# The load of one second-layer weight block, issued behind the attention's output rows instead of behind the second norm's turning

## The chip, the cores and the metric

The kernel runs on all eight cores of one Trainium2 chip. Each core has a tensor engine (PE), a vector engine (VectorE, DVE in the profile), a scalar engine (ScalarE, ACT), GpSimd (POOL) and SyncE (SP), and 16 DMA engines that bring data from memory into the on-chip buffers. The metric is the time of one execution on the device, in microseconds, taken on the slowest core. The cores do not talk to one another: each computes 64 of the 512 output rows from its own copies of the inputs.

## The reference

A trunk of two layers over 512 tokens of width 1024, in float32.

```
mod = silu(c) @ ada_w[layer] + ada_b[layer];  shift, scale, gate = split(mod)
h = rms_norm(x, ln_g[layer]) * (1 + scale) + shift
# layer 0: block-sparse attention (8 heads of 64) and an mLSTM memory (4 heads of 128)
#   side by side from one projection of h, joined, times w_out[0]
# layer 1:
u, v, z = split(h @ w_in[1]);  u = gelu(u);  v = layer_norm(gelu(v)) * ln_g + ln_b
sg = lower-triangular 128x128 mixing of v per channel group, plus bias
y = (u * sg * silu(z)) @ w_out[1]
x = x + gate * y            # after either layer
```

## The kernel before

Each core holds a window of 512 tokens that ends with its own 128 and gives out 64 rows of them. Weights stream in as blocks of 1 MB, 128 partitions by 2048 numbers. There are 32 such halves (HALVES): 0 to 11 of layer 0's input projection, 12 to 15 of its output projection (y0a, y0b), 16 to 19 of the columns v of layer 1 (cv0, cv1), 20 to 23 of u (cu), 24 to 27 of z (cz), 28 to 31 of the last projection (y1). Besides them come the blocks of ada_w, from which shift, scale and gate are made.

Halves 0 to 19 are split: ScalarE copies a block's rounded part to w_hi (split_hi, line 872, counted at line 831), VectorE subtracts to get w_lo, and PE makes three products of the parts at line 565. Halves 20 to 31 are plain: PE multiplies the block as it lies (paired, line 591), 8 products to a half.

The order of the work is one list, written out by hand in plan(), lines 74 to 103. Every engine walks the whole list (walk, line 346) and does what it has an entry for, in that order. SyncE issues the block loads of the list (STREAM) into the five slots of raw; a load waits until the block five places before it has been used (lines 358 to 377). Three plain halves (EARLY, lines 55 and 227) don't go through raw. ScalarE's queue brings them into buffers that the attention has left: half 20 into act, half 21 into the space vals_probs, which held the memory's values and then the turned probabilities of heads 4 to 7 (pt_b), half 24 into pt_a. Each has a list entry "early", which on ScalarE calls early_load (line 1013) and does nothing on other engines. PE waits for half 21 in paired (line 582), at ("gemm", 21, 0).

Around the change the list goes: "pv" 2 and 3, the attention's last products (attended, line 748); "split" 15; "y" 2 to 4, in which ScalarE copies two rows of the attention's output to y_hi once VectorE has emptied their products (y_high, line 999); the output projection, "gemm" 13 to 15; "x1", the second norm's statistics; "ada" 6 and 7, layer 1's gate, which PE sums from four blocks of ada_w (line 779), between them "mod" 5, the last of shift and scale; "h1t" 0 and 1, in which PE turns the normalised rows (line 761); the splits 17 to 19 and the products of layer 1. GpSimd loads the layer norm's gain and bias, two rows repeated over all partitions, behind the last turned probabilities (load_ln, line 462).

Of the kernel before, what the change touches and what calls it, by code (L numbers as in the profile page):

```python
# [73 lines left out]
def plan():  # L74

    return [("stats",), ("rstd",), ("fold",), ("part", 0, 0), ("pre", 0, 0), ("part", 0, 1), ("xn", 0, 2),
            ("pre", 0, 1), ("premod", 0), ("h", 0, 2), ("xn", 2, 4), ("pre", 1, 0), ("pre", 1, 1), ("xn", 4, 6),
            ("gpart", 0, 0), ("premod", 1), ("pre", 2, 0), ("pre", 2, 1), ("h", 2, 4), ("premod", 2),
            ("pre", 3, 0), ("pre", 3, 1), ("gpart", 0, 1), ("h", 4, 6), ("part", 1, 0), ("part", 1, 1),
            ("premod", 3), ("gpart", 1, 0), ("xn", 6, 8), ("h", 6, 8), ("split", 2), ("gpart", 1, 1), ("split", 3),  # L80
            ("conv", 0), ("gemm", 2, 0), ("split", 4), ("mv", 0), ("split", 5), ("split", 6), ("gemm", 3, 0),
            ("mv", 1), ("conv", 1), ("gemm", 4, 0), ("split", 7), ("gemm", 5, 0), ("gemm", 6, 0), ("ada", 0),
            ("conv", 2), ("gemm", 6, 1), ("gemm", 6, 2), ("conv", 3), ("xc",), ("gemm", 6, 3), ("ada", 1), ("mq",),
            ("gates",), ("split", 8), ("gemm", 7, 0), ("gate", 0), ("gate", 1), ("gtok",), ("adv", 2, 0, 0),
            ("lf",), ("gemm", 7, 1), ("mv", 2), ("cum",), ("split", 9), ("adv", 2, 0, 1), ("mqk",), ("arow",),
            ("adv", 2, 1, 0), ("gemm", 7, 2), ("split", 10), ("gemm", 7, 3), ("gemm", 8, 0), ("gemm", 9, 0),
            ("azt",), ("adv", 2, 1, 1), ("mv", 3), ("qt",), ("knorm",), ("gemm", 10, 0), ("mod", 2), ("bzt",),
            ("split", 11), ("gemm", 10, 1), ("kt", 0), ("kt", 1), ("kt", 2), ("kt", 3), ("mcol",), ("mb",),
            ("mod", 3), ("adv", 4, 0, 0), ("s", 0), ("s", 1), ("p", 0), ("p", 1), ("gemm", 10, 2), ("gemm", 10, 3),
            ("split", 12), ("mst", 0), ("gemm", 11, 0), ("adv", 4, 0, 1), ("ptr", 0), ("s", 2), ("s", 3),  # L90
            ("ptr", 1), ("mst", 1), ("p", 2), ("p", 3), ("mst", 2), ("mst", 3), ("split", 13), ("mpv", 0),
            ("mpv", 1), ("ptr", 2), ("s", 4), ("s", 5), ("ptr", 3), ("adv", 4, 1, 0), ("gemm", 11, 1), ("mpv", 2),
            ("p", 4), ("mpv", 3), ("mnt",), ("ptr", 4), ("early", 20), ("p", 5), ("adv", 4, 1, 1), ("ptr", 5),
            ("mnv",), ("mstat",), ("s", 6), ("s", 7), ("mnorm",), ("p", 6), ("gemm", 11, 2), ("gemm", 11, 3),
            ("p", 7), ("mod", 4), ("hbt",), ("y", 4, 8), ("pv", 0), ("ptr", 6), ("pv", 1), ("y", 0, 2), ("ptr", 7),
            ("split", 14), ("gemm", 12, 0), ("pv", 2), ("pv", 3), ("split", 15), ("y", 2, 4), ("gemm", 13, 0),
            ("split", 16), ("gemm", 14, 0), ("gemm", 15, 0), ("x1",), ("ada", 6), ("mod", 5), ("ada", 7),
            ("h1t", 0), ("split", 17), ("h1t", 1), ("early", 21), ("split", 18), ("split", 19), ("plain", 22),
            ("xsel",), ("gemm", 16, 0), ("gemm", 17, 0), ("early", 24), ("gemm", 18, 0), ("plain", 23),
            ("plain", 25), ("gemm", 19, 0), ("gemm", 20, 0), ("plain", 26), ("gemm", 21, 0), ("plain", 27),  # L100
            ("vnorm",), ("gemm", 22, 0), ("gemm", 23, 0), ("plain", 28), ("gemm", 24, 0), ("gemm", 25, 0),
            ("plain", 29), ("plain", 30), ("plain", 31), ("gemm", 26, 0), ("spat",), ("gemm", 27, 0), ("z1",),
            ("z1t",), ("gate1",), ("gemm", 28, 0), ("gemm", 29, 0), ("gemm", 30, 0), ("gemm", 31, 0)]


SCHED = plan()

STREAM = []
# [1416 lines left out]
```

How the kernel before makes its waits and increments, by code:

```python
        def product(eng, label):  # L306
            eng.wait_ge(psum_ready, READY[label])
            return psum[BANK[label]]
# [1 line left out]
        def after_emptied(eng, label):  # L311
            eng.wait_ge(emptied[EMPTIER[label]], EMPTY[label])
# [7 lines left out]
        def landed(eng, item):  # L321
            n = PLACE[item]
            eng.wait_ge(raw_in[n % RAW], 16 * (n // RAW + 1))
            return n % RAW
# [1 line left out]
        def half_done(eng, w):  # L327
            chunk = HALVES[w][0]
            if IS_LAST[w]:
                eng.wait_ge(psum_ready, READY[(chunk[0], 3 if chunk[0] in WHOLE else 0)])
            else:
                eng.wait_ge(part_done, (w + 1) - sum(IS_LAST[:w + 1]))
# [1 line left out]
        def sums_done(eng, n):  # L335
            if n // 2 * 2 in BY_DVE:
                eng.wait_ge(ada_step, 2 * KT * (BY_DVE.index(n // 2 * 2) + 1) - 1 + n % 2)
            else:
                after_emptied(eng, ("ada", n))
# [1 line left out]
        def low_ready(eng, w, part):  # L342
            eng.wait_ge(w_lo_ready, 2 * w + part + 1)
# [9 lines left out]
        @block.sync  # L354
# [4 lines left out]
                if n >= RAW:  # L359
                    last = STREAM[n - RAW]
                    if last[0] == "pre":
                        sp.wait_ge(psum_ready, READY[last])
                    elif last[0] == "ada" and last[1] // 2 * 2 in BY_DVE:
                        sp.wait_ge(ada_step, 2 * KT * BY_DVE.index(last[1] // 2 * 2) + 2 * KH * (last[2] + 1) - 1 + last[1] % 2)
# [11 lines left out]
            sp.wait_ge(out_ready, 1)  # L378
            sp.dma_start(out[:, :], res).then_inc(stored, 16)
            sp.wait_ge(stored, 16)
```

## Time and profile before

| | us |
|---|---|
| median of 3 runs | 236.85 (236.3 to 238.14) |
| the profiled execution | 237.38 |
| its span on the slowest core, core 2 | 235.6 |
| span of the fastest core | 230.1 |
| PE busy | 206.6 (88% of the span) |
| VectorE busy | 155.5 (66%) |
| ScalarE busy | 111.9 (47%) |
| GpSimd busy | 29.0 (12%) |

In all, 64.12 MB come and go at 272 GB/s. A span runs from a core's first instruction to its last, and times inside a trace count from there. The chain that ended last is made up of PE at 59% and waits for DMA at 28%. A DMA share is the mean part of a stretch in which the 16 DMA engines had a packet in work; it says nothing of how fast the packet went, which GB/s does.

### The profile page before, as it was taken

The page shows a single profiled execution, that of the slowest core. Times are in us where ns is not written, and L with a number is a line of the kernel's source. Part 1 is how long each engine was busy: PE and PEld are TensorE (multiplying, and loading weights), DVE is VectorE, ACT ScalarE, POOL GpSimd, SP SyncE. Part 2 cuts the span into 40 slices and gives each one's busy share as a digit, 9 for nine tenths or more (in the row PEclk, how much of TensorE's full clock was granted, in tenths as well). Part 3 has the DMA queues.
Part 4 walks back from the last instruction along what each step waited for, and adds up shares of the span by engine and source line. Part 5 has one row for each costly group of instructions (what it writes and reads, how often), then busy time and mean ns, then how long its engine had stood idle before and what let it go on. Part 6 is the DMA issues. An engine that isn't in the chain of part 4 may idle for free.

```text
span 235.6 us, 3254 instructions; the slowest of 8 cores (230.1 to 235.6 us)
## 1 busy us (share of the span) xinstructions
PE 206.6 (88%) x1181; PEld 144.6 (61%) x1181; DVE 155.5 (66%) x308; ACT 111.9 (47%) x191; POOL 29.0 (12%) x60
## 2 busy tenths in 40 slices
PE   0097998899999999979589999999999988989793
PEld 0045585688887666768478786787888456523320
DVE  0247743659799931999888688999987678520312
ACT  2356304617386236562647946553583588323200
POOL 4398300001300000000000100000110000061000
PEclk9999599799999999999979999999999999999998
DMA  6999999998689998804939904949949899999971
GB/s 157 268 342 341 338 337 310 353 328 302 209 275 289 325 331 302 338 25 150 312 95 310 366 18 154 398 163 288 365 127 356 275 289 320 334 330 349 355 317 45
DMA packets 9407, 64.12 MB, mean 272 GB/s; under 512 B 1072, under 2 KB 1200, under 8 KB 1968
## 3 DMA queue, kind: packets, MB, share of 16 engines
q1 hardware_dynamic: 8064, 57.94, 72.1%
q10 hardware_dynamic: 720, 3.89, 5.2%
q0 software_dynamic: 608, 2.10, 3.1%
q8 instruction: 9, 0.15, 0.3%
q14 instruction: 6, 0.05, 0.1%
HBM read 63.66 MB, written 0.26 MB: 271 GB/s over the span
## 4 chain that ended last, share of the span: by engine, by line
PE 59%; DMA 28%; ACT 5%; DVE 3%; issue 2%; SPq 1%; ACTq 0%; DVEq 0%
PE bank L565 34%; DMA raw<-ada_first 14%; DMA raw<-weights 8%; DMA pt_a<-weights 6%; PE bank L693 3%; ACT w_hi L831 3%; PE bank L785 3%; PE bank L591 3%; PE bank L511 2%; PE bank L738 2%; PE bank L756 2%; PE bank L685 2%; PE bank L528 1%; PE bank L675 1%; PE bank L520 1%
## 5 line engine op out<-in xcount | busy, mean ns | idle before, releaser
L1086 DVE TENSOR_TENSOR w_lo<-raw,w_hi 128x1024 fp32r<-128x1024 f32 x40 | 46.9, 1219 | 13.2 <-ACT w_hi L831 13.1
L565 PE MATMUL bank<-w_hi,h_hi 128*128 128x512 f32 x120 | 49.0, 408 | 1.8 <-DVE h_lo L1086 1.8
L565 PE MATMUL bank<-w_hi,h_lo 128*128 128x512 f32 x120 | 47.3, 394 | 0.0
L565 PE MATMUL bank<-w_lo,h_hi 128*128 128x512 f32 x120 | 47.2, 393 | 0.0
L831 ACT ACTIVATE w_hi<-raw 128x1024 fp32r<-128x1024 f32 x40 | 39.9, 1049 | 14.2 <-PE bank L565 7.5
L565 PEld LDWEIGHTS bank<-w_hi,h_hi 128*128 128x128 f32 x120 | 23.0, 191 | 9.5 <-issue 3.1
L565 PEld LDWEIGHTS bank<-w_lo,h_hi 128*128 128x128 f32 x120 | 22.8, 190 | 5.0
L565 PEld LDWEIGHTS bank<-w_hi,h_lo 128*128 128x128 f32 x120 | 22.9, 191 | 4.3
L1154 DVE SCALAR_TENSOR_TENSOR ada_row<-raw,c_pad,ada_row 128x512 f32<-128x512 f32 x28 | 19.2, 743 | 0.0
L591 PE MATMUL bank<-raw,bx_kt 128*64 128x512 f32 x72 | 16.6, 594 | 0.5 <-DMA raw<-weights 0.5
L488 PE MATMUL bank<-at_h_hi,ones 128*128 128x512 f32 x8 | 5.9, 910 | 11.5 <-DVE at_h_hi L1096 11.5
L831 ACT ACTIVATE ada_row<-bank 128x256 f32<-128x256 f32 (+1 forms) x12 | 5.3, 454 | 22.2 <-PE bank L511 14.3
L511 PE MATMUL bank<-raw,c_pad 128*32 128x256 f32 x128 | 10.6, 465 | 3.3 <-DMA raw<-ada_first 3.2
L565 PE MATMUL bank<-h_hi,w_hi 128*128 128x512 f32 x32 | 13.3, 416 | 0.0
L565 PE MATMUL bank<-h_hi,w_lo 128*128 128x512 f32 x32 | 13.2, 412 | 0.0
L565 PE MATMUL bank<-h_lo,w_hi 128*128 128x512 f32 x32 | 13.1, 409 | 0.0
L591 PEld LDWEIGHTS bank<-raw,bx_kt 128*64 128x64 f32 x72 | 5.4, 137 | 10.4 <-issue 9.8
L488 PEld LDWEIGHTS bank<-at_h_hi,ones 128*128 128x128 f32 x8 | 2.2, 289 | 14.4 <-issue 12.0
L864 ACT ACTIVATE h_hi<-act,mod,gain 128x512 fp32r<-128x512 f32 x8 | 6.1, 806 | 7.1 <-DVE act L1107 5.2
L448 POOL TENSOR_SCALAR_AFFINE_SELECT wts<-wts 128x512 f32<-128x512 f32 x1 | 0.6, 629 | 70.7 <-ACT wts L953 70.7
L1171 DVE TENSOR_SCALAR act<-act,gain,mod 128x512 f32<-128x512 f32 x8 | 4.5, 559 | 6.8 <-ACT h_hi L864 6.3
L1428 DVE SCALAR_TENSOR_TENSOR mk_v<-bank,cols,mk_v 128x128 f32<-128x128 f32 x4 | 1.1, 343 | 11.4 <-PE bank L804 11.4
(247 smaller groups left out, 330.7 us busy)
## 6 DMA issues: line engine op xcount, KB each, us to landing
raw<-weights SPq DMA_DIRECT2D x29, 1024.0 KB, 10.9
raw<-ada SPq DMA_DIRECT2D x16, 1024.0 KB, 8.1
raw<-ada_first SPq DMA_DIRECT2D x8, 1024.0 KB, 15.2
act<-x_t SPq DMA_DIRECT2D x2, 1024.0 KB, 9.8
act<-weights ACTq DMA_DIRECT2D x1, 1024.0 KB, 6.1
act<-ln_gb POOLq DMA_DIRECT2D x2, 512.0 KB, 6.5
vals_probs<-weights ACTq DMA_DIRECT2D x1, 1024.0 KB, 12.6
pt_a<-weights ACTq DMA_DIRECT2D x1, 1024.0 KB, 14.2
```

The source lines that it names most:

```text
L488: last = pe.matmul(b[:, :], ones[:, :], sq[:, 2 * n, :], start=n == 0, stop=n == KT // 2 - 1)
L511: last = pe.matmul(b[32 * j:32 * j + 32, 0:QC], c_pad[:, k, :], block[:, k, :], start=k < 4, stop=k >= 4, tile_position=(0, 32 * j))
L565: last = pe.matmul(b[:, :], lhs, rhs, start=first and i == 0 and n == 0, stop=final and i == KH - 1 and n == 2)
L591: last = pe.matmul(b[OWN_T * side:OWN_T * side + OWN_T, :], left[:, place[0], place[1]], block[:, 2 * kk + side, :], start=IS_FIRST[w] and ...
L685: last = pe.matmul(b[:, 0:P + 1], wts[:, h, t, :], mvals[:, t, h, 0:P + 1], start=t == 0, stop=t == SLOTS - 1)
L693: last = pe.transpose(b[:, P * q:P * q + P], src(q), ident[:, :])
L738: pe.matmul(b[:, :], qt[r, h // 2, :], kt[r, h // 2, :], start=True, stop=False, tile_position=(DA * e, 0))
L785: last = pe.matmul(b[32 * j:32 * j + 32, :], c_pad[:, KH * kh + j, :], raw[:, s, j, :], start=kh == 0, stop=kh == 1, tile_position=(0, 32 ...
L831: return nc.scalar.activation(dst, src, ACT.Copy)
L864: nc.scalar.activation(h_hi[:, k, :], act[:, k, :], ACT.Identity, bias=mod[:, 0, k:k + 1], scale=gain[:, 0, k:k + 1]).then_inc(h_hi_ready, 1)
L1086: return v_e.tensor_tensor(dst, whole, hi.bitcast(F32), ALU.subtract)
L1154: ins = v_e.scalar_tensor_tensor(out=ada_row[:, e, :], in0=raw[:, s, j, :], scalar=c_pad[:, k, 0:1], in1=ada_row[:, e, :], op0=ALU.mult, o ...
```

## The change

The entry ("early", 21) stands behind ("y", 2, 4) in the list, where it stood behind ("h1t", 1). It makes ScalarE issue the 1 MB load of half 21 at that point of its order. The condition in early_load (n == 1: the product ("pv", 3) is made) is the same, and nothing else is touched.

```diff
-            ("split", 14), ("gemm", 12, 0), ("pv", 2), ("pv", 3), ("split", 15), ("y", 2, 4), ("gemm", 13, 0),
-            ("split", 16), ("gemm", 14, 0), ("gemm", 15, 0), ("x1",), ("ada", 6), ("mod", 5), ("ada", 7),
-            ("h1t", 0), ("split", 17), ("h1t", 1), ("early", 21), ("split", 18), ("split", 19), ("plain", 22),
+            ("split", 14), ("gemm", 12, 0), ("pv", 2), ("pv", 3), ("split", 15), ("y", 2, 4), ("early", 21),
+            ("gemm", 13, 0), ("split", 16), ("gemm", 14, 0), ("gemm", 15, 0), ("x1",), ("ada", 6), ("mod", 5),
+            ("ada", 7), ("h1t", 0), ("split", 17), ("h1t", 1), ("split", 18), ("split", 19), ("plain", 22),
```

## Rows read from the trace of the kernel before

**Rows 1.** The cores: span and mean granted TensorE clock.

```profile
core 2: 235.6 us, clock 0.968
core 7: 235.4 us, clock 0.962
```

**Rows 2.** Chain that ended last, core 2: start, length, piece.

```profile
198.56 14.17 DMA pt_a<-weights
...
218.27 11.41 DMA raw<-weights
```

**Rows 3.** PE's waits, core 2, 184 to 236: total us, times, longest.

```profile
PE bank L591 <- DMA vals_probs<-weights: 1.4, 1, 1.4
PE bank L591 <- DMA raw<-weights: 0.5, 1, 0.5
PE bank L591 <- DMA pt_a<-weights: 0.3, 1, 0.3
```

**Rows 4.** Timeline of PE on core 7: start, length, instruction, [idle before <- releaser].

```profile
212.64 1.94 PE L591 MATMUL bank<-pt_a,bx_kt 128*64 128x512 f32 x8 [1.44 <-DMA pt_a<-weights]
...
229.55 1.94 PE L591 MATMUL bank<-raw,bx_kt 128*64 128x512 f32 x8 [0.52 <-DMA raw<-weights]
```

**Rows 5.** Windows of core 2: engines busy, PEclk, then DMA share and GB/s.

```profile
174.00:180.00 6.00, 6.00 (x49) 5.07 (x46) 4.41 (x8) 3.64 (x6) 0.00 (x0) 1.00 0.97 320
180.00:186.00 6.00, 6.00 (x36) 3.62 (x34) 4.87 (x6) 1.90 (x4) 0.00 (x0) 1.00 0.78 294
186.00:194.00 8.00, 7.56 (x48) 4.41 (x47) 5.69 (x16) 6.68 (x15) 0.00 (x0) 1.00 0.97 284
194.00:224.00 30.00, 25.53 (x127) 13.22 (x128) 11.95 (x23) 12.08 (x18) 5.04 (x4) 1.00 0.99 335
224.00:228.00 4.00, 3.98 (x20) 1.26 (x18) 0.65 (x1) 0.00 (x0) 0.00 (x0) 1.00 1.01 426
...
176.00:180.00 4.00, 4.00 (x19) 3.28 (x18) 2.81 (x5) 1.64 (x4) 0.00 (x0) 1.00 1.03 387
```

**Rows 6.** Timeline of ScalarE, core 2: start, length, instruction, [idle before <- releaser].

```profile
175.74 0.57 ACT L831 ACTIVATE h_hi<-wts 128x128 fp32r<-128x128 f32 x2
178.67 1.06 ACT L831 ACTIVATE w_hi<-raw 128x1024 fp32r<-128x1024 f32 x1 [2.36 <-PE bank L565]
```

**Rows 7.** The load of half 21 on core 2: issue, and us to landing.

```profile
L1026 ACTq DMA_DIRECT2D vals_probs<-weights x1: 368/368/368, 194.5 to 194.5; - x1
...
vals_probs<-weights ACTq DMA_DIRECT2D x1, 1024.0 KB, 12.6
```

**Rows 8.** Windows of core 3, columns as in rows 5.

```profile
174.00:176.00 2.00, 2.00 (x10) 1.66 (x9) 0.84 (x1) 2.00 (x2) 0.00 (x0) 1.00 0.48 188
176.00:180.00 4.00, 4.00 (x23) 2.73 (x25) 3.44 (x5) 0.73 (x3) 0.00 (x0) 1.00 0.92 303
180.00:186.00 6.00, 6.00 (x48) 2.57 (x40) 3.88 (x15) 3.92 (x8) 0.00 (x0) 1.00 0.94 340
...
194.00:224.00 30.00, 27.03 (x136) 11.96 (x134) 8.83 (x18) 7.43 (x11) 5.04 (x4) 1.00 0.97 323
224.00:228.00 4.00, 2.14 (x10) 0.57 (x8) 1.39 (x2) 0.00 (x0) 0.00 (x0) 1.00 0.00 0
```

**Rows 9.** Second block of ada 7, core 2: issue by SyncE, and us to landing.

```profile
178.27 0.33 SPq L377 DMA_DIRECT2D raw<-ada  x1
...
raw<-ada SPq DMA_DIRECT2D x1, 1024.0 KB, 7.5
```

**Rows 10.** Timeline of PE, core 2: ada 7, and half 21.

```profile
186.78 1.92 PE L785 MATMUL bank<-raw,c_pad 128*32 128x512 f32 x16
...
207.15 1.94 PE L591 MATMUL bank<-vals_probs,bx_kt 128*64 128x512 f32 x8 [1.38 <-DMA vals_probs<-weights]
```

**Rows 11.** Core 1: PE at half 21, and a window behind it.

```profile
203.03 3.63 PE L591 MATMUL bank<-vals_probs,bx_kt 128*64 128x512 f32 x8 [2.05 <-DMA vals_probs<-weights]
...
204.00:205.00 1.00, 1.00 (x6) 0.36 (x4) 0.00 (x0) 0.00 (x0) 0.92 (x2) 0.50 1.07 393
```

## The prediction

> **What bounds the kernel now.** I read the cores first. Core 2 ends last, at 235.6 us, and core 7 at 235.4 [rows 1]. The profiled execution took 237.38 us, 1.8 beyond that span; the median of the three runs is 236.85, 0.53 below it. The sum is made against 237.38 and then lowered by 0.53.
>
> The chain of waits says what ends last: a load of 14.2 us into pt_a (half 24) to 212.7, products, then a weight load of 11.4 us that lands at 229.7 [rows 2]. PE itself waits little from 184 on: 1.4 us for the load that is moved (half 21), 0.3 for half 24, 0.5 for the last weight load, 2.2 together [rows 3]; on core 7 it is 1.4 and 0.5, so 1.9 [rows 4]. Two things run nearly abreast: transfers that must land, and a PE chain some 2 us shorter.
>
> The windows of core 2 tell how full the transfers are [rows 5]. From 174 to 228 they move 320 x 6, 294 x 6, 284 x 8, 335 x 30 and 426 x 4 (GB/s times us), 17.7 MB. That is what is issued for this time, 17 loads of 1.049 MB (14 by SyncE, two early halves, the two norm rows). The share of DMA time is 0.97 to 1.01 in every stage but 180 to 186, where it is 0.78. The bytes are the same in any order, so the moved load can only buy time by filling a hole.
>
> **The change, part by part.** *Where the load goes.* Its wait is for the last of the attention's products. ScalarE's y_high(2, 4), now ahead of it, waits for the emptying of that same product, so the load adds no wait. The copies of y_high run from 175.74 to 176.31, and the next, of split 16, starts at 178.67 after 2.36 us of idleness [rows 6]. The issue, 0.37 us [rows 7], lies in that idleness: zero, at most 0.37 if the idleness were gone. At the old place, 194.48, it ran beside copies, so taking it out gives nothing either. The load thus starts at about 176.2, 18.3 us sooner. It alone moves; SyncE's and GpSimd's issues keep their order, and on ScalarE's queue it overtakes nothing, half 24 being behind it as before.
>
> *What its consumer gains.* It took 12.6 us to land, at 207.1 [rows 7]. Even at half that speed it would land at 201.4, and PE asks at 205.8 (207.15 less the wait, [rows 10]). So 1.4 us of wait go. Next late is half 24. Two loads on ScalarE's queue took 18.2 us together (194.5 to 212.7); one takes some 9 from 198.6, to 207.7, and PE would ask at 211. Its 0.3 goes as well, and PE comes to half 24 up to 1.7 us sooner. The 0.5 at the end is ruled by the bytes.
>
> *What the bytes gain.* This term decides, since the last load has all others ahead of it. In 180 to 186, 22% of the engines' time is free, 1.3 us, and 3% of the 8 us behind it are 0.2 more: 1.5 at most. The lower end comes from the neighbour. Core 3 moves 340 GB/s while core 2 moves 294, together 634; from 194 to 224 they make 658, from 176 to 180 they made 690; and when core 3 has stopped, core 2 rises to 426 [rows 5, 8]. That looks like a limit in common. Then core 2's hole holds (658 - 634) to (690 - 634) GB/s x 6 us, 0.14 to 0.34 MB. But core 3 runs some 5 us ahead and has a hole of its own at 174 to 176, at 188 GB/s with a share of 0.48 [rows 8]; its moved load is out by then and fills it to 340, 0.30 MB. Together 0.44 to 0.64 MB over 658 GB/s are 0.7 to 1.0 us. Between 0.7 and 1.5 I take 1.0, by the pair's rows, as they see the rate and the share only the engines' time.
>
> The Trainium skill (HBM Reference, Specifications) says that the two cores of a memory domain share its bandwidth, some 358 GB/s each with both streaming, and that a core alone measures about 425. Core 2's 426 beside a silent core 3 agrees. With that page's 716 for the pair the hole would hold 82 x 6 = 0.49 MB and the gain would be near 1.2 us, an estimate from the page.
>
> *What it costs.* From 176.2 the load shares the engines with ada 7's two blocks and the rest of the norm rows. PE takes ada 7 at 186.78 [rows 10]; its second block, issued at 178.27, lands at 185.8 [rows 9]: 1.0 us of cover. At 180, of four loads (4.19 MB) 1.92 are moved and 2.27 left. At 387 GB/s, as from 176 to 180, they are in at 185.9; at the usual 335 at 186.8; at the 294 of the stage itself at 187.7; at 284 at 188.0. So PE is late by 0 to 1.2 us there, 0.2 the likeliest, and the second norm's turning behind it likewise. Splits 17 to 19 follow in the same stream. They land later by what part of the load no hole takes: 0.55 of 1.05 MB at my value, 1.6 us at 335 GB/s. I have counted no cover for them in rows; that bounds PE's loss there from 0 to 1.6, and I take 0.5, as blocks issued in 182 to 187 are wanted only behind the turning. PE keeps about 1.0 of its 1.7 us at half 24.
>
> **Sum.** Bytes -1.0; PE's chain -1.0 or better (1.7 less 0.2 and 0.5); issue 0. That execution would take 236.4 with core 2's span at 234.6, and against the median it is 236.85 less 1.05, **235.8 us**. Its own band, from the term's ends, is 235.3 to 236.3.
>
> **Rivals.** *Hidden anyway.* The limit in common holds in 180 to 186 too, the last bytes land when they did, and what PE gains at 205.8 it waits for the last blocks. For it: 634 is within 4% of 658. Against it: the 690 of 176 to 180. It gives 236.85, give or take 0.5.
>
> *All of PE's waits go.* If the bytes gain at their upper end and 0.6 us more, PE's chain is the bound: 2.2 off core 2 and 1.9 off core 7 leave spans of 233.4 and 233.5, 2.1 less, so 234.7. For it: 387 and 426 GB/s do occur. Against it: the share of 0.99 over the 30 us at 335, where nothing is left to fill.
>
> *Slower: ada 7 late, and the clock falls.* The place is PE's step at 186.78. What idleness can cost stands on core 1: PE waits 2.05 us for this very load, the granted clock is then 0.50 (1.2 instead of 2.4 GHz), and eight products take 3.63 us against 1.94 on core 2 [rows 10, 11]. If the moved load slows SyncE's stream to 284 GB/s, PE idles 1.2 there, a fallen clock takes 1.7 more, and 2.9 less the 2.2 of waits that go is +0.7: 237.6. With splits 17 to 19 late by 1.6 as well, 239.2. It decides from a landing of ada 7's second block at 189.0 (185.8, 1.0 of cover, 2.2 of waits), or at 187.3 where the clock falls. Against it: PE runs without a gap up to there, and the wait of 1.4 us for half 21 costs core 2 no clock.
>
> How the engines divide themselves between queues sets a part of this rival's chance. From 194.5 to 207.1 the moved load had 1.05 MB of some 4.1 moved [rows 5, 7], a quarter. With a quarter again, ada 7's second block has 2.6 MB of others and itself to get through at three quarters of 350 GB/s, and lands at 186.1. By the Trainium skill (DMA: Bandwidth & Descriptors, Queues, rings and completion order) each engine goes round-robin between the queues that have work, packet by packet; if that were an even split, the whole load would be through first, and the block would land at 186.6, an estimate by that rule. It speaks against the change, yet stays under 187.3, and by it I leave the rival 0.13 and not less.
>
> That the load does not move is no case: ScalarE's order is the list's.
>
> **Numbers.** Forecast 0.52, hidden anyway 0.22, all waits gone 0.13, slower 0.13. One per cent, 2.4 us, is about what can be told from no change. Faster by more (under 234.5): the better half of the third case and a tail of the first, 0.10. Slower by more (over 239.2): the worst part of the last, 0.06, and 0.02 for what no case holds, 0.08. Within: 0.82. The range leaves out a tenth on either side: from 234.5 in the third case to 238.0 in the last.
>
> **What would show it.** Right: the issue on core 2 near 176, no wait of PE for vals_probs, a share of 0.9 or more in 180 to 186, the last weight load landing about 1 us sooner. Hidden: the same issue, but GB/s in 180 to 186 near 294 and a wait of about 1.5 us for raw at the end. Slower: PE idle ahead of the products at 186.8 and a granted clock under 1.00 behind. I am wrong in the mechanism if PE waits for ada 7 by more than 1.2 us, or if the last landing moves while the rate in 180 to 186 does not.

## The result and the profile after

The changed kernel takes 236.12 us in the median of 20 runs, the kernel before 237.12 us; the ratio is 0.9955, with a 95% interval of 0.9935 to 0.9975. By that ratio it is 1.07 us less, where 235.8 us and 1.05 us less had been forecast. In two more comparisons, each on one chip, the ratio came out at 0.9917 (0.9881 to 0.9953) and 0.9940 (0.9903 to 0.9976). The profiled execution of the changed kernel was one of its slow runs (238.9 us, a span of 237.1 on core 6), so it is read on core 2, with a span of 233.0; where the slowest core matters, the later profiles serve.

Windows of core 2, with the columns of [rows 5]:

```profile
174.00:180.00 6.00, 6.00 (x28) 4.97 (x27) 4.67 (x8) 2.79 (x5) 0.00 (x0) 1.00 0.94 314
180.00:186.00 6.00, 6.00 (x43) 3.25 (x42) 4.00 (x10) 2.29 (x7) 0.00 (x0) 1.00 1.01 315
186.00:194.00 8.00, 5.98 (x35) 3.38 (x32) 4.77 (x12) 5.46 (x10) 0.00 (x0) 1.00 1.00 332
194.00:224.00 30.00, 27.27 (x138) 13.57 (x139) 12.84 (x23) 12.33 (x18) 5.04 (x4) 1.00 1.00 346
224.00:228.00 4.00, 4.00 (x22) 1.36 (x20) 0.00 (x0) 0.00 (x0) 0.00 (x0) 1.00 0.42 178
```

The hole is shut: the DMA share of 180 to 186 was 0.78 and is 1.01. But the rate there rose only from 294 to 315 GB/s, not to the 377 that 294 / 0.78 gives. At the end the picture turns over: in 224 to 228 the engines still moved 426 GB/s before, and now they are busy for 0.42 of the time and move 178; about half of that shift comes from core 2 being 1.5 us ahead here, as it begins ada 6 at 182.41 and not at 183.95.

The first line below is the load's issue on core 2, which was at 194.5 [rows 7]; then come, from the timeline, SyncE's issue of ada 7's second block and, from the view of DMA issues, its time to landing [rows 9]:

```profile
L1026 ACTq DMA_DIRECT2D vals_probs<-weights x1: 334/334/334, 174.5 to 174.5; - x1
```

```profile
176.73 0.33 SPq L377 DMA_DIRECT2D raw<-ada  x1
```

```profile
raw<-ada SPq DMA_DIRECT2D x1, 1024.0 KB, 11.1
```

PE's timeline on core 2 [rows 3, 10]:

```profile
182.41 1.92 PE L785 MATMUL bank<-raw,c_pad 128*32 128x512 f32 x16
...
187.89 1.07 PE L785 MATMUL bank<-raw,c_pad 128*32 128x512 f32 x8 [1.58 <-DMA raw<-ada]
...
204.08 1.94 PE L591 MATMUL bank<-act,bx_kt 128*64 128x512 f32 x8
205.85 1.89 PE L591 MATMUL bank<-vals_probs,bx_kt 128*64 128x512 f32 x8
207.57 3.60 PE L591 MATMUL bank<-raw,bx_kt 128*64 128x512 f32 x16
211.00 1.89 PE L591 MATMUL bank<-pt_a,bx_kt 128*64 128x512 f32 x8
...
221.83 7.10 PE L591 MATMUL bank<-raw,bx_kt 128*64 128x512 f32 x32
```

Ada 7's second block takes 11.1 us instead of 7.5, and PE waits 1.58 us for it, where it waited for nothing. From half 20 to the end it waits for no load any more: half 21 follows half 20 at once, so does half 24, and the last 32 products run in one piece of 7.10 us.

That suggests a measure for all kernels below. Stretch A runs from PE's start on ada 6 (the first L785 row, 182.41 here) to its start on half 20 (the first L591 row, 204.08), stretch B from there to the end of the core's span. Before, on core 2, half 20 began at 203.83, so A was 203.83 less 183.95, 19.88 us, and B 31.8 us. After, A is 21.67 and B is 233.0 less 204.08, 28.9. So 1.8 us are lost and 2.9 gained. The table has the means over the eight cores of one profiled execution each, and the ratio from the timed runs. The column "last load" is the time from PE's start on ada 6 to the landing of SyncE's last weight block, a mean over the eight cores too.

| kernel | A, us | B, us | A + B | last load, us | ratio to before (95%) |
|---|---|---|---|---|---|
| before | 19.9 | 32.0 | 51.9 | 45.9 | 1 |
| changed | 21.4 | 29.7 | 51.1 | 44.8 | 0.9955 (0.9935 to 0.9975) |
| changed, `again` | 21.6 | 29.5 | 51.1 | 44.8 | 0.9917 (0.9881 to 0.9953) |
| changed, `again_b` | 21.7 | 29.3 | 51.0 | 44.6 | 0.9940 (0.9903 to 0.9976) |
| `behind_split16` | 21.8 | 29.8 | 51.6 | 45.6 | 0.9956 (0.9925 to 0.9987) |
| `turn_first` | 22.1 | 29.4 | 51.5 | 45.2 | 0.9937 (0.9906 to 0.9968) |
| `on_sync` | 22.5 | 29.2 | 51.6 | 45.1 | 0.9969 (0.9933 to 1.0004) |
| `behind_ada7` | 20.0 | 32.1 | 52.1 | 46.1 | 1.0019 (0.9988 to 1.0051) |
| `in_halves` | 21.1 | 31.1 | 52.3 | 46.3 | 0.9992 (0.9963 to 1.0022) |
| `ln_late` | 21.7 | 33.3 | 55.0 | 49.0 | 1.0095 (1.0065 to 1.0125) |
| `no_load` | 19.9 | 29.2 | 49.1 | 43.0 | 0.9879 (0.9817 to 0.9940) |

The executions differ by some tenths in these sums, and by a microsecond in where ada 6 begins; only the ratios are timed. The metric is the slowest core, and there these stretches show less than the means do: A + B is 51.7 and 51.2 us on cores 2 and 7 before, 52.1 on core 1 of `again` and 51.7 on core 4 of `again_b`. The timed runs show the gain on both: beside `again_b` the mean of the eight spans fell from 232.8 to 231.7 us and the longest from 235.4 to 234.4 (means over the runs that the ratio uses). In which stretch the slowest core gains, single profiles don't tell.

### The profile page after: what moved, and what is told of

Same layout as the page of the kernel before. It is cut to its first block, busy times and chain, and to the rows that moved or that the text cites. A ratio compares the mean times of both kernels' runs of the same rounds, so it can differ in the third digit from the quotient of the medians.

```text
span 237.1 us, 3254 instructions; the slowest of 8 cores (228.7 to 237.1 us)
## 1 busy us (share of the span) xinstructions
PE 208.2 (88%) x1181; PEld 145.2 (61%) x1181; DVE 155.9 (66%) x308; ACT 112.0 (47%) x191; POOL 28.9 (12%) x60
## 4 chain that ended last, share of the span: by engine, by line
PE 54%; DMA 28%; ACT 7%; DVE 6%; issue 2%; SPq 1%; ACTq 0%; DVEq 0%
PE bank L565 29%; DMA raw<-ada_first 15%; PE bank L591 6%; DMA pt_a<-weights 5%; DMA raw<-ada 5%; ACT w_hi L831 5%; PE bank L693 3%; DMA raw<-weights 3%; PE bank L785 2%; PE bank L511 2%; DVE w_lo L1086 2%; PE bank L738 2%; PE bank L685 2%; PE bank L675 1%; PE bank L528 1%
## 5 line engine op out<-in xcount | busy, mean ns | idle before, releaser
L565 PE MATMUL bank<-w_hi,h_hi 128*128 128x512 f32 x120 | 49.1, 409 | 1.2 <-DVE h_lo L1086 1.2
L488 PE MATMUL bank<-at_h_hi,ones 128*128 128x512 f32 x8 | 6.8, 1004 | 11.0 <-DVE at_h_hi L1096 11.0
L591 PE MATMUL bank<-raw,bx_kt 128*64 128x512 f32 x72 | 16.2, 592 | 0.0
L591 PEld LDWEIGHTS bank<-raw,bx_kt 128*64 128x64 f32 x72 | 5.5, 137 | 9.4 <-issue 8.8
L785 PE MATMUL bank<-raw,c_pad 128*32 128x512 f32 x64 | 8.5, 638 | 1.8 <-DMA raw<-ada 1.8
L511 PEld LDWEIGHTS bank<-raw,c_pad 128*32 128x32 f32 x128 | 4.4, 126 | 8.2 <-issue 7.4
## 6 DMA issues: line engine op xcount, KB each, us to landing
raw<-weights SPq DMA_DIRECT2D x29, 1024.0 KB, 10.2
vals_probs<-weights ACTq DMA_DIRECT2D x1, 1024.0 KB, 12.7
pt_a<-weights ACTq DMA_DIRECT2D x1, 1024.0 KB, 12.5
```

What stands on the lines that cost most here:

```text
L488: last = pe.matmul(b[:, :], ones[:, :], sq[:, 2 * n, :], start=n == 0, stop=n == KT // 2 - 1)
L511: last = pe.matmul(b[32 * j:32 * j + 32, 0:QC], c_pad[:, k, :], block[:, k, :], start=k < 4, stop=k >= 4, tile_position=(0, 32 * j))
L565: last = pe.matmul(b[:, :], lhs, rhs, start=first and i == 0 and n == 0, stop=final and i == KH - 1 and n == 2)
L591: last = pe.matmul(b[OWN_T * side:OWN_T * side + OWN_T, :], left[:, place[0], place[1]], block[:, 2 * kk + side, :], start=IS_FIRST[w] and ...
L785: last = pe.matmul(b[32 * j:32 * j + 32, :], c_pad[:, KH * kh + j, :], raw[:, s, j, :], start=kh == 0, stop=kh == 1, tile_position=(0, 32 ...
```

## The experiments

Two theories stood against each other. **Bytes**, the prediction's: a gain comes only from transfers moved into the hole. **PE**, its rival, which the trace of after favoured, as PE meets no load in B any more: the time is set by PE's chain, and the wait of 1.58 us at ada 7 is what the change still pays. The first four kernels ran on one chip.

### The changed kernel again

> The changed kernel once more, beside the others on one chip. Its trace (core 2) showed PE waiting 1.6 us for ada 7's second block, and no wait for a load from there to the end. Theory PE (the chain of PE from ada 7 on sets the end): the ratio to the kernel before is again about 0.995, and the profile of the slowest core has a wait of 1.2 to 2 us for raw<-ada and less than 0.6 us of waits for loads behind it. Theory bytes (the last landing sets the end, as the prediction had it): the same ratio, but PE waits for the last weight load on the slowest core.

The ratio is 0.9917. On the slowest core (core 1) PE waits 2.3 us at ada 7 and for no load behind it. The ratio is what both expected, or better; the waits are the PE theory's. The last load is the other half of the picture. Before, PE's products on it begin 0.14 us or less behind its landing on every core but one, so the landing sets the end. In the three profiles of the changed kernel the gap is still that short on 16 of 24 cores, with the landing 1.1 us sooner or more. On core 2 of the first one PE and the load are abreast, as no wait shows. On the slowest core of each PE is behind: its products begin 1.9, 1.1 and 0.3 us after the landing, so there the end is PE's, delayed at ada 7.

### The load behind ada 7

```diff
-  ("y", 2, 4), ("early", 21), ... ("ada", 7), ("h1t", 0),
+  ("y", 2, 4), ...                ("ada", 7), ("early", 21), ("h1t", 0),
```

> The load of half 21 issued on ScalarE behind its copy of ada 7's sums, near 188 us: 6 us sooner than in the kernel before, but after ada 7's blocks have landed. Theory PE: ada 7 is on time, the load lands near 201 and all waits of PE for it go, so the time is 1.7 to 2.2 us below before (ratio 0.991 to 0.993), faster than the changed kernel. Theory bytes: the hole at 180 to 186 stays open, the last landing is where it was, and the time is that of before within 0.3 us (ratio 1.000).

The ratio is 1.0019 (0.9988 to 1.0051): nothing is gained. Waits of PE on the slowest core, core 0, from 180 on (total us, times, longest), and its windows:

```profile
PE bank L591 <- DMA raw<-weights: 2.6, 5, 0.9
```

```profile
180.00:186.00 6.00, 6.00 (x45) 3.51 (x47) 4.06 (x8) 2.04 (x7) 0.00 (x0) 1.00 0.87 298
...
224.00:228.00 4.00, 3.31 (x16) 1.05 (x16) 0.00 (x0) 0.00 (x0) 0.00 (x0) 1.00 0.74 311
```

PE no longer waits for half 21 or for ada 7, and yet waits 2.6 us in five pieces for the blocks of SyncE. The load has come 6 us sooner than before, past the hole. This kernel has all that the PE theory asked for, and the gain isn't there. What PE stops waiting for in one place it waits for in another, as the last load lands no sooner (46.1 us behind ada 6's start, 45.9 before).

### The load in SyncE's queue, behind ada 7's blocks

```diff
+                if (kind, m, kh) == ("ada", 7, 1):
+                    sp.wait_ge(psum_ready, READY[("pv", 3)])
+                    sp.dma_start(early[1], ...).then_inc(early_in[1], 16)
```

> The load of half 21 issued by SyncE right behind ada 7's second block, in the same queue, so it cannot take the engines from that block; ScalarE issues none. Issue near 178, landing near 189. Both the hole is filled and ada 7 is on time. Theory PE: 1.7 to 2.2 us below before (ratio 0.991 to 0.993), no wait for raw<-ada. Theory bytes: 1.0 us below before as in the changed kernel (ratio 0.995 to 0.996). If the load only pushed the splits' blocks 17 to 19 back, a wait of PE on w_lo or h_lo of layer 1 grows instead and the time is 0 to 1 us below before.

The ratio is 0.9969 (0.9933 to 1.0004). Ada 7 is on time, and what stands behind the load in the queue is late instead. Timeline of core 4, the slowest; first ScalarE, then PE:

```profile
192.54 2.01 ACT L834 ACTIVATE w_hi<-raw 128x1024 fp32r<-128x1024 f32 x2 [1.67 <-DMA raw<-weights]
```

```profile
197.00 0.47 PE L568 MATMUL bank<-w_hi,h_hi 128*128 128x512 f32 x1 [3.13 <-DVE h_lo L1091]
```

Split 17's block is 1.67 us late, and PE's wait before half 17's products, 1.33 us on core 2 before, is 3.13. Behind it eight of the products start 0.43 us apart instead of 0.23, at a granted clock of 0.50 from 198 to 201, so the wait costs PE more than its own length. So it was not ada 7 in particular. Whatever stands behind the megabyte is late by something like 2 us, and the order of the queue decides only which block that is. The PE theory's 1.7 to 2.2 us lie outside the interval, the bytes' 1.0 lies in it, and the third outcome named ahead of the run, 0 to 1 us, is what came.

### Without the load

```diff
-                    pe.wait_ge(early_in[n], 16)
+                    if n != 1:
+                        pe.wait_ge(early_in[n], 16)
```

> Half 21 is not loaded at all; PE multiplies what lies in its space. It leaves out 1.05 MB of transfers and their wait. Theory PE: the waits of PE go and ada 7 is on time, 2.2 us below before (ratio 0.990 to 0.992), no more, since PE's chain has nothing else to give. Theory bytes: 1.05 MB at 335 GB/s is 3.1 us less (ratio 0.987).

PE multiplies whatever lies in the space, so the output is not the reference's; only the time is used. The ratio is 0.9879 (0.9817 to 0.9940), 2.9 us of 236.8. It lies between the two numbers, nearer to the bytes' 3.1, but its interval holds both. The use of the kernel is another: against before, the megabyte is worth 0.0121 of the time; against the changed kernel of the same chip (0.9917) 0.0038, or 0.9 us, and against the mean of its three ratios (0.9937) 1.4 us. So the early load costs about a half of what the late one did, and the rest fits into the hole; with an interval of 1.4 us to either side that is a rough figure. The landing of the last load says it less sharply: 2.9 us sooner than before without the load, 1.1 with the load early.

### The turning ahead of ada 7

```diff
-  ("ada", 7), ("h1t", 0), ("split", 17), ("h1t", 1),
+  ("h1t", 0), ("ada", 7), ("split", 17), ("h1t", 1),
```

> The changed kernel, with the first half of the second norm's turning (h1t 0) ahead of ada 7 on every engine, so that nothing of layer 1 waits for ada 7's second block; all loads keep their order. Theory bytes: the wait of 1.5 to 2 us at ada 7 was no part of the end, and the time is that of the changed kernel within 0.3 us (ratio 0.992 to 0.996). Theory mixed (that wait is paid on the slow cores, because PE meets no load behind it): up to 1.5 us faster than the changed kernel (ratio near 0.989).

The ratio is 0.9937, that of the changed kernel. PE doesn't wait for ada 7; on core 7, the slowest, its waits from 180 on are these:

```profile
PE bank L565 <- DVE h_lo L1086: 2.0, 1, 2.0
PE bank L766 <- DVE gain L1134: 1.7, 1, 1.7
```

The test is not as clean as meant. Ada 7's products had covered the time in which VectorE finishes the norm, and with them moved PE stands idle there for 1.7 us. A is 22.1 us, no shorter than in the changed kernel. Since a new wait stands in the place of the old one, the run doesn't show what removing the old one alone would bring.

### The norm rows late

```diff
-                    pool.wait_ge(psum_ready, READY[("ptr", AH - 1)])
+                    pool.wait_ge(psum_ready, READY[("h1t", 1)])
```

> The changed kernel, with GpSimd's two norm rows (1.05 MB) loaded behind the turning, near 190 us, and not near 172. One megabyte goes in early and another comes out: ada 7's blocks land sooner, but the engines have less to do from 174 to 186. Theory bytes: the gain is given back, time as before within 0.4 us (ratio 0.999 to 1.001). Theory that the late ada 7 is what limits the gain: faster than the changed kernel by 1 us or more (ratio 0.990).

The ratio is 1.0095 (1.0065 to 1.0125), 2.3 us above before and some 3.7 above the changed kernel's mean. Windows of core 5, the slowest:

```profile
172.00:174.00 2.00, 2.00 (x29) 1.63 (x29) 2.00 (x2) 2.00 (x3) 0.00 (x0) 1.00 0.01 4
174.00:180.00 6.00, 6.00 (x34) 4.90 (x31) 4.74 (x9) 3.22 (x5) 0.00 (x0) 1.00 0.61 180
...
224.00:230.00 6.00, 4.86 (x24) 1.54 (x22) 0.69 (x1) 0.60 (x1) 0.00 (x0) 1.00 1.00 373
```

Now 174 to 180 has the hole, with 180 GB/s, and the engines are full to the end. The other megabyte, taken out of the early stages, costs more than the first gained: 1.05 MB at 335 GB/s are 3.1 us, and the last load lands 49.0 us behind ada 6's start, 4.3 later than in the changed kernel. That SyncE's next blocks cannot fill the hole, because they wait for their slots, is read from the order of the loads; no run tests it. This supports the bytes: the theory named the sign, against one that expected a gain of another microsecond. Its size was a miss, as the time of before within 0.4 us had been expected. A second expectation missed too: ada 7's second block came no sooner. On core 5 it took 11.1 us to land, as on core 2 of the changed kernel, and PE waited 1.6 us for it. So the norm rows are not the main part of what makes it late.

### The load behind split 16

```diff
-  ("y", 2, 4), ("early", 21), ("gemm", 13, 0), ("split", 16),
+  ("y", 2, 4), ("gemm", 13, 0), ("split", 16), ("early", 21),
```

> The load of half 21 issued behind ScalarE's copies of split 16, near 181 us, between the changed kernel's place (176) and the one behind ada 7 (187) that gained nothing. The norm rows have landed by then, and ada 7's second block is half through. Theory bytes: most of the hole at 180 to 186 is still filled, ratio 0.995 to 0.998, between the two; PE's wait at ada 7 is 0.5 to 1.5 us. If what matters is the shortness of the queue before 180, the ratio is near 1.000.

The ratio is 0.9956 (0.9925 to 0.9987). On the slowest core, core 6, the load is issued at 178.1, 5.2 us ahead of ada 6; in the changed kernel that was 7.9 on core 2 (182.41 less 174.5), and behind ada 7 it is 4.8 us after ada 6's start. So the step back is smaller than had been meant, and the load gains about as much, though the last load lands only 0.3 us sooner than before in this profile. On core 6 PE waits 1.0 us for ada 7 and 1.4 us for raw in B: the two ends of the same account.

### The load in two halves

```diff
+                if part is not None:
+                    ks = slice(2 * part, 2 * part + 2)
+                    act_e.dma_start(early[n][:, ks], ...[:, ks]).then_inc(early_in[n], 16)
+                    return
```

One half was issued at the changed kernel's place, the other behind ada 7. The changed kernel ran beside it.

> The changed kernel a third time, beside the next one on one chip: ratio 0.992 to 0.996 to the kernel before, with PE waiting 1.5 to 2.5 us for ada 7's second block on the slow cores.

It came out at 0.9940, within what was expected; on the slowest core, core 4, PE waits 2.0 us for ada 7 and for no load after it.

> The load of half 21 in two: 0.52 MB at the changed kernel's place near 176, as much as the hole of 180 to 186 holds by its DMA share, and 0.52 MB behind ada 7, near 187. Theory bytes with a late ada 7 as its price: the bytes gain nearly as in the changed kernel, ada 7 is late by less than 1 us and PE's clock stays at 1.00, so the stretch of PE from ada 6 to half 20 goes from 22.2 back to about 20.5 us; the end is set by the bytes, 0 to 0.7 us below the changed kernel (ratio 0.990 to 0.995). If the rate in 180 to 186 is at its limit in common already with half of the load, it is 0.5 us above the changed kernel (ratio 0.997).

The ratio is 0.9992 (0.9963 to 1.0022), a miss of the first outcome: no gain is seen; the second, 0.997, lies in the interval. A is 21.1 us, so part of the price is paid, B has lost only 0.9, and the last load lands no sooner than before (46.3 us). Windows of core 6, the slowest:

```profile
180.00:186.00 6.00, 5.50 (x40) 2.60 (x38) 3.97 (x10) 3.10 (x7) 0.00 (x0) 1.00 0.98 317
186.00:194.00 8.00, 6.18 (x33) 3.52 (x34) 5.49 (x13) 6.46 (x14) 0.00 (x0) 1.00 0.99 311
```

Half the bytes at the early place fill the share as the whole does (0.98), which is in line with the milder of the two outcomes, a limit in common that is reached already. Why the result is no better than with nothing early stays open, and it speaks against the bytes as they are told here: bytes moved early did not bring the last ones sooner. On core 6 the two halves took 10.2 and 11.5 us to land; on all eight cores the later half took 11.5 us as a mean, where the whole load took 12.0 from the same place in `behind_ada7`. So the cut itself may cost something; that wasn't tried by itself.

## Why the prediction was right, and where it wasn't

*Where the load goes, and the issue at no cost:* right. It was issued 20 us sooner on core 2 (174.5 against 194.5), 1.5 of which are that core's earlier arrival at ada 6, and nothing on ScalarE came later for it.

*The consumer:* right. All three of PE's waits for loads in B are gone on core 2 and on the slowest cores of two of the three profiles; on the third 0.3 us is left, and on the cores that run ahead 0.3 to 1.5. B shrank by 2.9 us on core 2, where the waits came to 2.2.

*The bytes, 1.0 us:* right in size, and in mechanism as far as the last load sets the end, which on the slowest core of the changed kernel it no longer does. From 174 to 186 a core moved, as a mean over the eight, 297 and 294 GB/s before, 325 and 320 after: (28 + 26) x 6, 0.32 MB more, at 335 GB/s 1.0 us. In `again` it was 0.25 MB and in `again_b` 0.15. On core 2 the last load landed 45.7 us after the start of ada 6 before (229.67 less 183.95), and 44.5 after (216.36 + 10.5 less 182.41): 1.3 us sooner, and 1.1 to 1.2 as the mean over the cores in the three profiles. The upper end of 1.5, taken from the share of 0.78, had no room in it. At share 1.01 the rate is 315 GB/s, so a free share of engine time was not all free rate. Core 2 is an extreme there: over the eight cores the share went from 0.88 to 1.00 and the rate from 294 to 321, where 294 / 0.88 would be 334. The lower end, from the pair's sums, was the better way: cores 2 and 3 made 634 GB/s in 180 to 186 before, 654 after (315 and 339), close to the 658 that had been set as the limit. Such sums of a pair take it that both cores start at the same time; each trace counts from its own core's first instruction, and no run shows it.

The Trainium skill (HBM Reference, Specifications) puts the pair's limit at 716 GB/s. As a ceiling over a few microseconds the traces do not bear it out, if the two cores start together: in the changed kernel cores 6 and 7 moved 350 and 397 GB/s in 178 to 182, 747 between them. As a rate to count on it was too high: in 180 to 186, with the share at its top, cores 2 and 3 stayed at 654, and there the row decides.

*The cost, 0.2 us at ada 7, at most 1.2:* wrong. PE was late by 1.6 us on core 2, by 2.3 on core 1 of `again`, 2.0 on core 4 of `again_b`. The step that failed is the estimate of when the four loads are through, 186.8 at 335 GB/s. Counted from PE's start on ada 6 that is 2.8 us; the block landed 5.4 us behind that start (187.85 less 182.41). PE came 1.5 us sooner in this execution, but so did the issue of the block (176.73 for 178.27), so that explains nothing. Two things were left out. The engines did not go on at the 320 GB/s of 174 to 180, nor at 335 behind it, but at 314 and 315. And the four loads are not alone. This is what core 2 moved from the issue of ada 7's first block to the landing of its second, 173.84 to 187.85, q1 being SyncE's queue and q10 ScalarE's:

```profile
q1 hardware_dynamic: 352, 2.62, 61.3%
q10 hardware_dynamic: 144, 1.05, 21.4%
```

Ada 7's two blocks are 2.10 of the 2.62 MB. The other 0.5 MB belong to the blocks that SyncE issued behind them from 180.69 on, and at 315 GB/s they are 1.6 us. A third slip went the other way: the 1.0 us of cover was counted too low. The second block's products are the last eight of the sixteen that begin at 186.78, so PE asks for it 0.9 us later than was reckoned; with that in the sum the forecast wait would have been nothing.

For splits 17 to 19, 0.5 us had been taken; on core 2 there was no loss behind ada 7 (A grew by 1.8, and 1.6 of that is the wait).

By the text's own test, "I am wrong in the mechanism if PE waits for ada 7 by more than 1.2 us", a part of the mechanism failed: the price is some 1.5 to 2 us and not 0.7. That did not make the kernel slower, because B gave back more than the 2.2 us of waits. The net of PE's chain on core 2 is 1.8 less 2.9, -1.1, and -1.0 had been written; two errors of about a microsecond cancelled. That part of the hit was luck.

*The slower rival* happened in all its steps but the last. PE idle at ada 7, then the lower clock: core 1 of `again`, PE's timeline and then a window:

```profile
188.50 1.57 PE L785 MATMUL bank<-raw,c_pad 128*32 128x512 f32 x8 [2.26 <-DMA raw<-ada]
190.00 1.97 PE L766 MATMUL bank<-cols,pt_a 128*128 128x128 f32 x8
```

```profile
190.00:192.00 2.00, 2.00 (x14) 1.67 (x12) 0.85 (x3) 0.68 (x2) 0.00 (x0) 0.50 0.94 311
```

The eight turning products take 1.97 us, where core 2 of the changed kernel took 1.09, at a granted clock of 0.50, 1.2 GHz. On cores 0 and 6 of the changed kernel's first profile the eight products of ada 7 behind the wait took 1.93 and 1.64 us, for 1.07 on core 2, and the granted clock was 0.50 (189 to 190) and 0.51 (191 to 193) there too. Stretch A is 23.3 us on core 1 of `again`, 3.4 more than before, as that rival had reckoned (1.2 and 1.7, or more). And B is 28.7 with no wait for a load, 3.3 less than the mean before, so the two cancel on this core. The rival put the relief at 2.2; that is why it ended on the wrong side.

The point on the round-robin rule of the Trainium skill (DMA: Bandwidth & Descriptors, Queues, rings and completion order) had its estimate of 186.6 beside one of 186.1 by rows. The landing at 187.85 is later than both. The moved load itself tells them apart: it took 12.5 us (174.47 to 186.93), in which core 2 moved about 3.9 MB at 314 GB/s, so its 1.05 MB had a quarter of them, as by rows. It was not through long before the others, as an even split would have it.

*Hidden anyway* is excluded by the ratio. *All of PE's waits go* named rightly what would vanish from B, and it did vanish, but at the price of A. What sets the end now? On the cores of the changed kernel that end last B is at 28.7 (core 1 of `again`, core 4 of `again_b`), the least in any kernel, with no wait for loads; A has the waits. Both are waits for bytes of the same full queue, earlier or later. `behind_ada7`, with A free and B full of waits, shows that being on time at ada 7 brings nothing when the hole stays open; `no_load`, with both short (49.1), shows that fewer bytes do. The miss of `in_halves` is not covered by this account, nor is the full size of the loss in `ln_late`. A version that beats the changed kernel was not found.

## What to carry to other kernels

In this kernel the DMA engines are full from some point to the end, and moving a load helped only where it went into an earlier hole. In such a case measure the hole in GB/s and not in busy share alone. Whatever stood behind the moved load was late in its stead, so look up who asks for it and how much cover there is, and count the blocks that are issued before it lands; changing the queue only picked another victim. A wait that disappears is no gain by itself: compare the stretches ahead of and behind a fixed instruction on PE, and the landing of the last load, on all cores and on the slowest.

## What had not been expected of the hardware

On core 2 a DMA share of 0.78 at 294 GB/s became 1.01 at 315: 29% more busy time moved 7% more. Over the eight cores it was 13% more time for 9% more bytes. And half a load (0.52 MB) on ScalarE's queue, issued behind ada 7, took 10.9 to 12.6 us to land beside SyncE's stream, hardly less than the 10.8 to 13.0 of the whole megabyte from the same place. The other half, issued early, took 6.3 to 11.6, for 10.0 to 12.7 of the whole. So the time to landing followed the size only in part. Last, blocks issued later on SyncE's queue had moved some 0.5 MB before the one ahead of them had landed (core 2 of the changed kernel).
